# A streaming-encoder block on eight cores: the modulation product turned round, its queries moved, and attention's first sums of a pair put off

### What is the reference?

```python
c_act = jax.nn.silu(c)
mod = c_act @ w_ada[l] + b_ada[l]          # (16, 1024) @ (1024, 6144), float32
shift1, scale1, gate1, shift2, scale2, gate2 = jnp.split(mod, 6, axis=-1)
h = modulate(rms_norm(x, norm1_g[l]), shift1, scale1)
proj = h @ w_in[l]
...
y_a = gla_branch(...)                      # gated linear attention, 4 heads, chunks of 64
y_b = mla_branch(...)                      # latent attention, 16 heads, block-causal
gates = jax.nn.sigmoid(merge_logits + b_merge[l])
mixed = (gate_a * y_a + gate_b * y_b) @ w_out[l]
x = x + gate1[:, None, :] * mixed
h2 = modulate(rms_norm(x, norm2_g[l]), shift2, scale2)
ff = jnp.square(jax.nn.relu(h2 @ mlp_w1[l])) @ mlp_w2[l]
x = x + gate2[:, None, :] * ff

# in mla_branch
sc = jnp.einsum('bhqd,bkhd->bhqk', qi, k).astype(jnp.float32) * scale
p = jax.nn.softmax(jnp.where(mask[None, None], sc, -jnp.inf), axis=-1)
return jnp.einsum('bhqk,bkhd->bqhd', p, v)
```

### What does the change do?

The modulation's product takes the two columns of activations as the stationary operand and moves the matrix past it, 512 columns at a time; the result, two rows, is copied by VectorE and turned back into columns by four small transposes one unit later, with the bias added to eight values in one operation. AD and AE so have one unit more each. In step k = 1 the queries' units (heads[9:29]) no longer follow the modulation but are woven with the linear attention's GA, GQ and GG, as in step 0. In attention, the sums of a pair's key tiles 0, 1 and 2 are all formed in the pair's turn 3, after its scores; before, each was formed one turn after its scores. Later tiles stay as they were.

```diff
@@ -93,7 +93,7 @@
 
 
 
-UNITS = {"PRO": 1, "AD": 4, "AE": 8, "AG": 1, "CV": 52, "X": 10, "N": 5, "L": 4, "LT": 3, "K": 9, "V": 9, "Q": 20,
+UNITS = {"PRO": 1, "AD": 5, "AE": 9, "AG": 1, "CV": 52, "X": 10, "N": 5, "L": 4, "LT": 3, "K": 9, "V": 9, "Q": 20,
          "GA": 1, "GQ": 4, "GG": 8, "GT": 4, "KV": 12, "R": 12, "MH": 1, "MI": 1, "M": 32, "W": 8, "XX": 4, "NN": 5,
          "M1": 32, "M2": 64}
 
@@ -152,13 +152,13 @@
             main += w[:1] + xx[:1] + w[1:2] + xx[1:2] + w[2:] + late[:1] + xx[2:3] + late[1:3] + xx[3:] + late[3:]
             main += part("NN", m) + part("M1", m) + part("M2", m)
         elif k == 1:
-            main += lat + weave(heads[:9] + heads[29:], part("AE", 0) + part("AG", 0)) + heads[9:29]
+            main += lat + weave(heads[:9] + heads[29:], part("AE", 0) + part("AG", 0))
         else:
             main += lat
         if k < NN:
             gla = part("GA", k) + weave(part("GQ", k) + part("GG", k), part("X", k + 1) if k + 1 < NN else [])
-            if k == 0:
-                gla = weave(gla, heads)
+            if k <= 1:
+                gla = weave(gla, heads if k == 0 else heads[9:29])
             gla += part("GT", k)
             if k >= 1:
                 gla += part("MH", k - 1)
@@ -268,7 +268,7 @@
         identb = sb("identb", [128, 128], BF16)
         rows = sb("rows", [128, 128], F32)
         cols = sb("cols", [128, 104], F32)
-        cact = sb("cact", [128, 2, 8], F32)
+        cact = sb("cact", [128, 8, 2], F32)
         modcol = sb("modcol", [128, 4, 8, 2], F32)
         gcol = sb("gcol", [128, 2, 8, 2], F32)
         gcols = sb("gcols", [128, 2, 2, 8], F32)
@@ -513,17 +513,25 @@
                 def run(n):
                     places = ada_at[kind]
                     pe.wait_ge(*at("cact"))
-                    for u in range(UNITS[kind]):
-                        banks = [grab((kind, u, g), (kind + "_out", u, g)) for g in range(4)]
-                        for i in range(4):
-                            q = 4 * u + i
-                            w = places[q % len(places)].rearrange("p (k c) -> p k c", k=2)
-                            pe.wait_ge(*at(f"ada{q % len(places)}", kind, q))
+                    pieces = UNITS[kind] - 1
+                    for u in range(pieces + 1):
+                        if u < pieces:
+                            bank = grab((kind, u), (kind + "_row", u))
+                            take_tmp("bt", (kind, u), ("pe_adt", kind, u))
+                            for i in range(4):
+                                q = 4 * u + i
+                                w = places[q % len(places)].rearrange("p (k c) -> p k c", k=2)
+                                pe.wait_ge(*at(f"ada{q % len(places)}", kind, q))
+                                for k2 in range(2):
+                                    ins = T.matmul(GB[bank][0:2, :], lhsT=cact[:, 2 * i + k2, :], rhs=w[:, k2, :], start=(i == 0 and k2 == 0), stop=(i == 3 and k2 == 1))
+                                ins.then_inc(*sig("pe_ada", kind, q))
+                        if u:
+                            row = bt[tmp_of[(kind, u - 1)][0]]
+                            bank = grab((kind, "t", u - 1), (kind + "_out", u - 1))
+                            pe.wait_ge(*at(kind + "_row", u - 1))
                             for g in range(4):
-                                for k2 in range(2):
-                                    ins = T.matmul(GB[banks[g]][:, 0:2], lhsT=w[:, k2, 128 * g:128 * g + 128], rhs=cact[:, :, 2 * i + k2],
-                                                   start=(i == 0 and k2 == 0), stop=(i == 3 and k2 == 1))
-                            ins.then_inc(*sig("pe_ada", kind, q))
+                                ins = T.transpose(out=GB[bank][:, 2 * g:2 * g + 2], in_=row[0:2, 128 * g:128 * g + 128], identity=identf[0:2, 0:2])
+                            ins.then_inc(*sig("pe_adt", kind, u - 1))
                         yield
                 return run
 
@@ -724,6 +732,10 @@
 
             def attention(n):
                 S_ = steps_of(n)
+
+                turn_of = {}
+                for s in range(S_):
+                    turn_of.setdefault(max(s + 1, s - step(n, s)[1] + 3), []).append(s)
                 for _ in range(LEAD):
                     yield
                 for s in range(S_ + 2):
@@ -744,8 +756,8 @@
                             pe.wait_ge(*at(f"q{p % 2}", n, p))
                             pe.wait_ge(*at("masks"))
                             T.matmul(SC[ab][:, 0:w], lhsT=KB[0:rows_, 2 * slot + ab, 128 * (kt % 4):128 * (kt % 4) + 128], rhs=QB[0:rows_, 2 * (p % 2) + ab, c0:TB], start=True, stop=True).then_inc(*sig("pe_sc", n, s, ab))
-                    if 1 <= s <= S_:
-                        p, kt, NK = step(n, s - 1)
+                    for r in turn_of.get(s, ()):
+                        p, kt, NK = step(n, r)
                         i, c0, w = geom(n, kt)
                         slot = kslot(n, p, kt // 4)
                         for ab in range(2):
@@ -753,8 +765,8 @@
                                 for point in take(("O", n, p, ab), ("o", ab), (("OT", n, p, ab),)):
                                     pe.wait_ge(*at(*point))
                             pe.wait_ge(*at(f"v{slot}", n, p, kt // 4))
-                            pe.wait_ge(*at("P", n, s - 1, ab))
-                            T.matmul(OB[ab][:, c0:TB], lhsT=VB[slot][:, kt % 4, 64 * ab:64 * ab + 128], rhs=PB[ab][(s - 1) % 3][:, 0:w], start=(kt == 0), stop=(kt == NK - 1)).then_inc(*sig("pe_av", n, s - 1, ab))
+                            pe.wait_ge(*at("P", n, r, ab))
+                            T.matmul(OB[ab][:, c0:TB], lhsT=VB[slot][:, kt % 4, 64 * ab:64 * ab + 128], rhs=PB[ab][r % 3][:, 0:w], start=(kt == 0), stop=(kt == NK - 1)).then_inc(*sig("pe_av", n, r, ab))
                     yield
 
             def merge(n):
@@ -1096,7 +1108,7 @@
                 X.tensor_scalar(out=cols[0:64, 85:86], in0=cols[0:64, 85:86], scalar1=96.0 ** -0.5, scalar2=None, op0=ALU.mult)
                 X.tensor_scalar(out=cols[:, 64:82], in0=cols[:, 64:82], scalar1=0.5, scalar2=None, op0=ALU.mult).then_inc(*sig("cols"))
                 dve.wait_ge(*at("cth"))
-                X.scalar_tensor_tensor(out=cact[:, :, :].rearrange("p b k -> p (b k)"), in0=stat[:, 0:16], scalar=1.0, in1=cols[:, 87:103], op0=ALU.add, op1=ALU.mult).then_inc(*sig("cact0"))
+                X.scalar_tensor_tensor(out=cact[:, :, :], in0=stat[:, 0:16].rearrange("p (b k) -> p k b", b=2), scalar=1.0, in1=cols[:, 87:103].rearrange("p (b k) -> p k b", b=2), op0=ALU.add, op1=ALU.mult).then_inc(*sig("cact0"))
                 dve.wait_ge(*at("cact0"))
                 X.tensor_scalar(out=cact[:, :, :], in0=cact[:, :, :], scalar1=0.5, scalar2=None, op0=ALU.mult).then_inc(*sig("cact"))
                 dve.wait_ge(*at("cst2", "all"))
@@ -1148,26 +1160,32 @@
 
             def modulation(kind):
                 def run(n):
-                    for u in range(UNITS[kind]):
-                        dve.wait_ge(*at("pe_ada", kind, 4 * u + 3))
-                        for g in range(4):
-                            c = 4 * (u % 2) + g
+                    pieces = UNITS[kind] - 1
+                    for u in range(pieces + 1):
+                        if u < pieces:
+                            dve.wait_ge(*at("pe_ada", kind, 4 * u + 3))
+                            t = tmp("bt", kind, u)
+                            X.tensor_copy(out=t[0:2, :], in_=bank_f(kind, u)[0:2, :]).then_inc(*sig(kind + "_row", u))
+                        if u:
+                            r = u - 1
+                            c = 4 * (r % 2)
                             if kind == "AD":
-                                first, dst = 4 * u + g, modcol[:, u // 2, c, :]
-                            elif u < 4:
-                                first, dst = 24 + 4 * u + g, modcol[:, 2 + u // 2, c, :]
+                                first, dst = 4 * r, modcol[:, r // 2, c:c + 4, :]
+                            elif r < 4:
+                                first, dst = 24 + 4 * r, modcol[:, 2 + r // 2, c:c + 4, :]
                             else:
-                                first, dst = (16, 40)[(u - 4) // 2] + c, gcols[:, :, (u - 4) // 2, c]
-                            X.tensor_scalar(out=dst, in0=bank_f(kind, u, g)[:, 0:2], scalar1=cols[:, first:first + 1], scalar2=None, op0=ALU.add).then_inc(*sig(kind + "_out", u, g))
-                        which = 0 if kind == "AD" else 1
-                        if u == 3:
-                            dve.wait_ge(*at(kind + "_out", 3, 3))
-                            for b in range(2):
-                                ins = X.scalar_tensor_tensor(out=gcol[:, which, :, b], in0=modcol[:, 2 * which + 1, :, b], scalar=1.0, in1=cols[:, 48 + 8 * which:56 + 8 * which], op0=ALU.add, op1=ALU.mult)
-                            ins.then_inc(*sig("gcol", which))
-                        if u == 7:
```

(20 more changed lines are left out.)

### What did one profiled run look like?

How to read it: one execution, slowest core, us unless ns; L and a number is a source line. 1 busy time by engine, 2 the same in 40 slices (tenths; PEclk the granted TensorE clock), 3 DMA queues, 4 the chain that set the end, 5 groups by cost and what they waited for, 6 DMA issues and landing times.

```text
span 3882.5 us, 52374 instructions; the slowest of 8 cores (3832.1 to 3882.5 us)
## 1 busy us (share of the span) xinstructions
PE 3062.6 (79%) x14245; PEld 1500.3 (39%) x14499; DVE 971.2 (25%) x2004; ACT 1649.0 (42%) x3150; POOL 1194.6 (31%) x1809
## 2 busy tenths in 40 slices
PE   5556857568877899788997698769877898888789
PEld 5224733224433344333343244334433334343344
DVE  2323123331134201441024403440244102210020
ACT  0323115325444455446664244335543555456521
POOL 1532041364116420263103631453116310131133
PEclk9666558799989899899998999889989899899899
DMA  8678526977445344534345345534453343533434
GB/s 183 128 121 177 133 64 144 207 145 174 149 128 162 116 129 155 163 112 128 118 145 170 108 143 168 190 103 136 157 168 113 118 126 111 186 121 118 165 129 138
DMA packets 298118, 547.95 MB, mean 141 GB/s; under 512 B 60299, under 2 KB 195696, under 8 KB 293360
## 3 DMA queue, kind: packets, MB, share of 16 engines
q1 hardware_dynamic: 240928, 508.77, 42.0%
q0 software_dynamic: 56912, 35.82, 8.0%
HBM read 495.27 MB, written 112.31 MB: 156 GB/s over the span
## 4 chain that ended last, share of the span: by engine, by line
PE 59%; issue 9%; ACT 8%; POOL 7%; DVE 7%; DMA 6%; SPq 1%; DVEq 0%; POOLq 0%; ACTq 0%; another core or an unknown queue 0%
PE ps_g L805 11%; PE ps_g L823 11%; PE ps_g L774 8%; PE ps_g L648 7%; PE ps_o L757 5%; PE ps_sc L746 5%; PE ps_g L524 3%; POOL sb_stat L1461 3%; PE ps_g L789 2%; ACT sb_P L1045 2%; DMA V_s<-sb_vst 2%; DMA K_s<-sb_kst 2%; PE ps_g L559 1%; DVE sb_og L1343 1%; ACT sb_jnk L1027 1%
## 5 line engine op out<-in xcount | busy, mean ns | idle before, releaser
L1045 ACT ACTIVATE sb_P<-ps_sc,sb_rsk 128x512 bf16<-128x512 f32 (+3 forms) x1280 | 727.8, 621 | 662.3 <-PE ps_sc L746 657.4
L774 PE MATMUL ps_g<-sb_R,sb_slot 128*128 128x512 bf16 x1992 | 498.8, 398 | 85.5 <-DVE sb_vst L1271 33.4
L823 PE MATMUL ps_g<-sb_slot,sb_R 128*128 128x512 bf16 x2005 | 510.9, 392 | 2.6 <-issue 0.4
L805 PE MATMUL ps_g<-sb_h2T,sb_slot 128*128 128x512 bf16 x2001 | 472.1, 387 | 12.6 <-ACT sb_P L1045 6.8
L757 PE MATMUL ps_o<-sb_P,sb_VB 128*128 128x512 bf16 (+3 forms) x1234 | 353.6, 359 | 117.4 <-DVE sb_OT L1380 93.7
L746 PE MATMUL ps_sc<-sb_QB,sb_KB 96*128 96x512 bf16 (+4 forms) x1280 | 364.6, 361 | 20.9 <-ACT sb_P L1045 15.7
L1576 POOL TENSOR_TENSOR sb_R<-sb_bt 128x512 bf16<-128x512 f32 x256 | 265.6, 1039 | 369.5 <-ACT sb_bt L1073 364.5
L648 PE MATMUL ps_g<-sb_slot,sb_hT 128*128 128x512 bf16 x1244 | 340.9, 432 | 40.0 <-DVE sb_R L1331 13.9
L774 PEld LDWEIGHTS ps_g<-sb_R,sb_slot 128*128 128x128 bf16 x2048 | 201.4, 101 | 323.7 <-issue 127.9
L1459 POOL TENSOR_SCALAR sb_stat<-sb_stat 128x4 f32<-128x4 f32 (+2 forms) x256 | 60.6, 237 | 802.1 <-ACT sb_jnk L1027 477.7
L1587 POOL TENSOR_TENSOR sb_x<-sb_x,sb_bt 128x512 f32<-128x512 f32 x64 | 80.2, 1268 | 733.3 <-DVE sb_bt L1411 733.1
(11 more groups left out here) (177 smaller groups left out, 3636.2 us busy)
## 6 DMA issues: line engine op xcount, KB each, us to landing
sb_slot<-wt_s SPq DMA_DIRECT2D x500, 512.0 KB, 3.9
sb_x<-x SPq DMA_DIRECT2D x64, 512.0 KB, 10.6
sb_VB<-V_s SPq DMA_DIRECT2D x160, 192.0 KB, 4.2
sb_KB<-K_s SPq DMA_DIRECT2D x160, 128.0 KB, 4.4
wt_s<-mlp_w POOLq DMA_DIRECT2D x32, 512.0 KB, 9.8
out<-sb_x SPq DMA_DIRECT2D x32, 512.0 KB, 2.9
V_s<-sb_vst SPq DMA_DIRECT2D x32, 384.0 KB, 6.1
Q_s<-sb_qst SPq DMA_DIRECT2D x32, 384.0 KB, 3.8
```

Of the source, the lines that this page charges most:

```text
L774: ins = T.matmul(GB[bank][:, :], lhsT=w[:, kc, 128 * k2:128 * k2 + 128], rhs=src[:, kc, :], start=(kc == 0), stop=(kc == 7))
L805: ins = T.matmul(GB[bank][:, :], lhsT=w[:, kc, 128 * (f % 2):128 * (f % 2) + 128], rhs=h2T[:, kc, :], start=(kc == 0), stop=(kc == 7))
L823: ins = T.matmul(GB[bank][:, :], lhsT=R1[:, f, 128 * tt:128 * tt + 128], rhs=w[:, k, :], start=(f == 0), stop=(f == 31))
L1045: A.activation(out=PB[ab][s % 3][:, 0:w], in_=SC[ab][:, 0:w], func=AF.Exp, scale=rsk[:, b, kt, 2 * p + ab:2 * p + ab + 1]).then_inc(*sig(" ...
```

### How fast was the old version?

| | |
|---|---|
| median of 3 runs | 3890.74 us (3885.01 to 4143.81) |
| profiled execution, its own time | 3883.55 us |
| its span (slowest core of eight) | 3882.5 us |
| spans of the eight cores | 3832.1 to 3882.5 us |
| mean granted TensorE clock of that core | 0.875 |
| TensorE busy (PE) | 3062.6 us, 79% |
| TensorE weight loads (PEld) | 1500.3 us, 39% |
| ScalarE (ACT) busy | 1649.0 us, 42% |
| GpSimd (POOL) busy | 1194.6 us, 31% |
| VectorE (DVE) busy | 971.2 us, 25% |
| chain that ended last | PE 59%, issue 9%, ACT 8%, POOL 7%, DVE 7%, DMA 6% |

### What happened to the run time?

The kernel now needs 5.1% less time.

| | before | after |
|---|---|---|
| median | 3890.74 us of 3 runs, 3891.8 of 4 | 3696.74 us (3684.39 to 3992.97, 4 runs) |
| ratio to before | | 0.9494, 95% interval 0.9459 to 0.9528 |
| profiled execution, its own time | 3883.55 us | 3698.57 us |
| its span (slowest core) | 3882.5 us | 3697.3 us |
| mean granted clock of that core | 0.875 | 0.906 |

The account below looks back on a forecast made before the run. The prediction took TensorE, busy for 79% of the span, to bound the kernel. Its gains of 15 + 45 (modulation), 35 (queries) and 50 (attention) summed to 145 us, giving 3746 us, 8 times in 10 between 3695 and 3808.

Parts of the forecast that it names:

- Attention: forecast 50 us: Attention's first sums: TensorE's 93.7 + 20.7 us of waits for VectorE to empty the accumulators would go, counted as 50 us.
- The cover: Attention: each accumulator wait averages under 3 us, and two turns of other work, some 5 us each, cover it.
- the cut: Attention: some 10 us overlaps other stretches and part reappears at later waits on VectorE or ScalarE, so 50 us counted.
- way to the other side: Clock stays 0.5, wide f32 matmuls cost about 1.4 us; bunched sums delay ScalarE a microsecond or more per pair: 3930 us.
- 15 early: Four modulation units before the first block: they also wait on loads, so only 15 us of their 24 counted.
- 45 later: Eight later modulation units, 353 to 519 us: work shrinks about 49 us, loads allow some 50, 45 us taken.
- The queries: forecast 35 us: Step 1's queries woven with the linear-attention units: about 85 us instead of 121, 35 us gained.

### Why was the prediction right in direction and too cautious in size?

The forecast was 3746 us, 145 us less, with a range from 3695 to 3808. The kernel took 3696.7 us, and 0.9494 of 3890.7 is 3693.9: at and just past the lower end of the range. The main cause of the gain is that TensorE no longer stops ahead of attention's first sums. With these put off alone the kernel was 2.9% faster, 113 of some 197 us; the matrix alone gave 1.7%, the queries alone 0.6%. That the time came out so near the range is in part luck: the queries gave some 25 us less than forecast by the trace, which hid part of the 63 us that attention gave more.

**Attention: forecast 50 us, measured 113. This is the step that failed.** The forecast took TensorE's 114.4 us of waiting for the two accumulators, said that two turns of other work would cover it, and cut it to 50 because some overlapped other stretches and part would reappear at later waits. The cover and the cut held; a term was missing.

- The cut was nearly right. With attention's part alone, TensorE's idle time fell by 58 us (786 to 728, average of the eight cores): the waits for the accumulators are gone, and some 30 us came back at the scores' wait for the exponential (15.7 to 47.4 us). The rest of what came back was not traced.
- The clock's term was put at nothing, without a reason, although the profile before showed a mean granted clock of 0.875. TensorE's busy time fell by 48 us (3074 to 3026) for the same matmuls. A stop of a few microseconds costs its length, and then often the matmuls behind it run at 1.2 instead of 2.4 GHz for a while: after one stop of 3.49 us, 16 MLP matmuls took 6.14 us in place of 3.61. Not every stop does this: behind one of 2.26 us, at 1374.50 us of the same trace, 16 such matmuls took 3.61 us. If the clock is at one of these two levels, the time at the lower one can be taken from the granted clock c as 2 x (1 - c) x span. Averaged over the cores it was 932 us before and 826 with attention's change alone: 106 us less, in which half the work would be lost, so an estimate of 53 us beside the 48 read from the busy time.

58 and 48 make the 106 us by which the cores' mean span fell; the ratio of all runs gives 113 us.

That the second part is the clock and not the waiting is shown by the kernel in which the scores' matmul was repeated eight times ahead of 37 of the stops. It waited 65 us less at the accumulators and spent 64 us on the repeats, so TensorE came no sooner to the sums; the time at 1.2 GHz fell from 932 to 828 us in the traces, and from 950 to 844 us over all runs in its ratio, on one chip. The kernel was 0.7% faster (0.4 to 1.1%).

The Trainium skill, page "TensorE: Matmul & The Clock Gate", section "HAM oscillation — how this bites in real kernels", describes a matmul kernel that waits for loads between short bursts, so that each burst starts at the lower clock, and puts the penalty at half of the throttled time. The trace agrees: 6.14 against 3.61 us behind one stop, and 106 us less at the lower level beside 48 us less busy time.

One might think that the bunching of six sums is what pays. Put off by one turn, with four sums in a row, the kernel took 3697.3 us, the same; 1.7 us of waits were left. Covering the wait is what counts, and one turn covers it. The forecast's way to the other side had the six sums hold up ScalarE by a microsecond or more in each pair. They did, 84.5 us in 41 waits, but TensorE didn't wait for it: with four sums ScalarE's wait was 2.3 us, and the kernel and the scores' wait (45.4 against 45.1 us) stayed as they were.

**The matrix: forecast 60 us (15 early, 45 later), measured 58 in the trace; with the matrix's part alone, 67 by the ratio (43 to 91).** The mechanism was right. Before block 0 the gain was 10.3 us, in the later eight units 47.3. There TensorE's busy time fell from 125.6 to 78.4 us, and DMA rose from 145 to 217 GB/s: the stretch now waits for its matrix. But a row was misread on the way. The forecast priced a 512-column f32 matmul at 0.96 us by calling one row two matmuls; each f32 matmul leaves two records, so the row was one matmul in 1.92 us, and the granted clock there was 0.50 and not the 0.74 that the forecast took. (The 64 of a unit before were 32 for the same reason.) The last of the new ones, four matmuls that leave eight records, took 3.59 us, 0.90 us each, so the price was right by luck: counting two matmuls for one and taking no account of the half clock cancelled. The low clock of that stretch, 0.52, was the old form's own, and rose to 0.89 once the matrix moved. The other half of the way to the other side, 1.4 us each at a clock that stays low, did not come (by the row, 1.92 us would have been the price of it).

The Trainium skill, page "TensorE: Matmul & The Clock Gate", section "LDWEIGHTS (loading the stationary operand)", says that a load's time goes by the number of columns and not by the rows. The trace agrees in part: over the same 128 rows the load of 128 f32 columns took 333 ns at the median and that of two took 85 ns, so the columns count, but not in proportion. No run here varies the rows.

**The queries: forecast 35 us, measured about 10 in the trace; with the weaving alone, 24 by the ratio (7 to 40).** The forecast set 121 us for two stretches in a row against 85 woven, since GpSimd was idle in one and TensorE in the other. From the end of the modulation to step 1's state update the time went from 133.5 to 123.1 us in the whole change, and the update came 11.4 us sooner with the weaving alone, 5 us on top of the matrix alone. In most of the queries' stretch before, a query unit took a steady 3.83 us, as the step between these starts shows:

```profile
540.77 0.80 PE L613 MATMUL ps_g<-sb_wuq,sb_cqT 128*128 128x384 bf16 x2 [2.62 <-DVE sb_qb L1285]
541.36 0.63 PE L621 MATMUL ps_g<-sb_identb,sb_qb 128*96 128x128 bf16 x4
544.60 0.80 PE L613 MATMUL ps_g<-sb_wuq,sb_cqT 128*128 128x384 bf16 x2 [2.61 <-DVE sb_qb L1285]
```

Woven, the twenty took some 96 us (461 to 557), 4.8 each. One of the longest stops of that stretch reads, in the chain of waits after:

```profile
536.08 0.69 ACT sb_P L1057
...
536.78 1.28 ACT L1063
...
538.08 0.59 ACT sb_rec L1063
...
538.70 0.60 ACT sb_rec L1065
...
539.91 0.48 ACT sb_ft L965
...
540.49 0.56 DVE sb_stat L1309
...
541.27 0.92 POOL sb_stat L1477
...
542.33 1.05 POOL sb_stat L1479
...
543.75 0.42 DVE sb_qb L1303
```

The query's squares (sb_ft) stand behind an exponential, a load of ScalarE's function table (ACT_TABLE_LOAD in the timeline, 1.28 us) and a pair's logarithms; then the norm goes through VectorE, GpSimd and VectorE before TensorE may transpose. TensorE, in order too, stood 6.51 us before the linear attention's matmul that follows the transposes in its list. The unit's chain runs over four engines in order, so it lengthens with every other unit's work on any of them; busy shares of the engines did not show that. This reading of the chain was not tested by a run of its own.

### What carries over to other kernels?

Price a short stop on TensorE at its own length and again at the slower matmuls behind it: compare the same matmul's time behind a stop and away from one, and take the granted clock of the stretch into the sum. Where a wait recurs in a woven order, move its matmul one step later; no more was needed here. Don't count two woven chains as the longer of the two when each hops between engines that work in order: here 121 us were forecast to become 85, and 133.5 became 123.1. Read what stands ahead of each hop.

### What did the runs show of the hardware?

Work that does nothing made the kernel faster: 296 repeated matmuls in stops that were there anyway brought a ratio of 0.9928 and the mean granted clock of the dies' median cores from 0.881 and 0.878 to 0.892 and 0.891. And f32 matmuls of two columns, though they kept TensorE busy for 125.6 of 146.6 us, went with a granted clock of 0.52; the same product as 512-column matmuls, busy for 78.4 of 99.3 us, with 0.89.
